# A decoder trunk layer on eight cores: VectorE's work in another order, key and value copies moved to it, and paired GpSimd products

### Which function is being tuned?

```python
h = rms_norm(x, mix_norm_g)                     # x (2, 8192, 1024)
lru_x, lru_gate, conf_a, conf_b = split(h @ w_in, 4)
lru_x = causal_dwconv(lru_x, lru_conv_w, lru_conv_b)        # 4 taps
y_lru = rg_lru(lru_x, ...) * gelu(lru_gate)     # h_t = a_t*h_(t-1) + u_t
c = conf_a * sigmoid(conf_b)
c = silu(layer_norm(causal_dwconv(c, conf_conv_w, ...)))    # 31 taps
x = x + concat([y_lru, c]) @ w_out
h, m = rms_norm(x, xa_norm_g), rms_norm(mem, mem_norm_g)    # mem: 256 tokens
q = h @ w_q;  k, v = split(m @ w_kv, 2)         # 4 heads of 256
x = x + softmax(q k^T / 16) v @ w_o
h = rms_norm(x, ffn_norm_g)
g, u = split(h @ w_up, 2);  g = causal_dwconv(g, ...)       # 3 taps
x = x + (gelu(g) * u) @ w_down
return rms_norm(x, final_norm_g)
```

### What does the change do?

It does five things. (1) In the blocks ahead, VectorE's squares of later blocks and the products that normalise the memory (`dve_mT`) stand at other places, the latter in three parts. (2) In the own blocks, the scaling of the next block's input and the squares of the block after it, which stood among the gate copies at a block's end, stand between that block's scans; for the first own block the scaling goes ahead of the squares, and TensorE's projection `Z` of that block goes behind the sum of squares. (3) All twelve copies of keys and values are VectorE's, where ScalarE had half of them (two semaphores are renamed, not shown). (4) GpSimd's gated product takes two 128-channel groups in one instruction. (5) In attention, the sum of squares of block 2 and its factor come earlier, norm products (`dve_hn`) of blocks 2 and 3 stand between the copies of transposed probabilities, the last block's divisions come earlier, and in the FFN `dve_hn(9)` is spread over three steps.

```diff
--- before
+++ after
...
@@ -378,7 +378,8 @@
                 pe_G(h, t, 1)
                 pe_C(h, t, 3)
                 pe_G(h, t, 2)
-                pe_Z(h, n, 0)
+                if n < OWN0:
+                    pe_Z(h, n, 0)
                 pe_G(h, t, 3)
                 if t == 3:
                     h.wait_ge(s_xsm, 1)
@@ -387,6 +388,8 @@
                 if KV(t, 0) is not None:
                     pe_kv(h, KV(t, 0))
                 pe_ss(h, RS_AT(t)[0])
+                if n == OWN0:
+                    pe_Z(h, n, 0)
                 pe_Z(h, n, 1)
                 pe_Z(h, n, 2)
                 for r in RS_AT(t)[1:]:
@@ -448,15 +451,6 @@
                             h.wait_ge(s_idh, 1)
                         for k in range(8 * j, min(8 * j + 8, 31)):
                             h.activation(out=DG(3, k), in_=idh, func=AF.Copy, scale=P("ccw", k * 4 + 3)).then_inc(s_dgA, 1)
-                e = KV(t, 0)
-                if e is not None:
-                    h.wait_ge(s_kv, e + 1)
-                    if e < 8:
-                        h.activation(out=kT[:, e, :], in_=RB("kv", e)[:, 0:256], func=AF.Copy).then_inc(s_kvA, 1)
-                    else:
-                        mc, nh = (e - 8) // 2, (e - 8) % 2
-                        h.activation(out=vv[:, mc, nh * 512:(nh + 1) * 512], in_=RB("kv", e)[:, :],
-                                     func=AF.Copy).then_inc(s_kvA, 1)
                 if t < 3:
                     for n in RS_AT(t):
                         act_rs(h, n)
@@ -530,11 +526,13 @@
                 h.wait_ge(s_i, g - 1)
             h.tensor_copy(out=lxb[g % 2][:, 0:W], in_=PS[3 + g % 3][:, 0:W]).then_inc(s_lxb, 1)
 
-        def dve_hT(h, t):
+        def dve_hT(h, t, part=range(4)):
+            if t >= NT:
+                return
             W = TW[t]
             h.wait_ge(s_rsb, t + 1)
             h.wait_ge(s_xsq, 4 * t + 4)
-            for i in range(4):
+            for i in part:
                 x_ = xT[t % 3][:, 2 * i:2 * i + 2, 0:W]
                 r_ = rsb[t % 2][:, 0:W].rearrange("p (o w) -> p o w", o=1).broadcast_to([128, 2, W])
                 h.tensor_tensor(out=x_, in0=x_, in1=r_, op=ALU.mult).then_inc(s_hT, 1)
@@ -574,12 +572,13 @@
             h.tensor_copy(out=gtb[t % 2][:, j, 0:W], in_=RB("gate", q)[:, 0:W]).then_inc(s_gc, 1)
 
         def dve_kv(h, e):
+            done = s_kvE if e % 2 == 0 else s_kvO
             h.wait_ge(s_kv, e + 1)
             if e < 8:
-                h.tensor_copy(out=kT[:, e, :], in_=RB("kv", e)[:, 0:256]).then_inc(s_kvD, 1)
+                h.tensor_copy(out=kT[:, e, :], in_=RB("kv", e)[:, 0:256]).then_inc(done, 1)
             else:
                 mc, nh = (e - 8) // 2, (e - 8) % 2
-                h.tensor_copy(out=vv[:, mc, nh * 512:(nh + 1) * 512], in_=RB("kv", e)[:, :]).then_inc(s_kvD, 1)
+                h.tensor_copy(out=vv[:, mc, nh * 512:(nh + 1) * 512], in_=RB("kv", e)[:, :]).then_inc(done, 1)
 
 
         NX = lambda t: t + 2 if t < 2 else t + 3
@@ -588,6 +587,12 @@
             h.wait_ge(d_win1, 96)
             h.tensor_scalar(out=WIN[:, k, 512:2048], in0=WIN[:, k, 512:2048], scalar1=P("g1", k), scalar2=None,
                             op0=ALU.mult).then_inc(s_wgD, 1)
+
+        def dve_mT(h, ks):
+            h.wait_ge(s_rsm, 1)
+            for k in ks:
+                h.scalar_tensor_tensor(out=mT[:, k, :], in0=mT0[:, k, :], scalar=P("gm", k), in1=rsm[:, :],
+                                       op0=ALU.mult, op1=ALU.mult).then_inc(s_mT, 1)
 
         def dve_lru(h):
             dve_zx(h, 0, 0)
@@ -605,12 +610,18 @@
                     dve_cin(h, t, 0)
                     dve_st(h, t, 1)
                     dve_lx(h, t, 3)
+                    dve_xsq(h, t + 2, 0)
+                    dve_xsq(h, t + 2, 1)
                     dve_scan(h, t - 1, 1)
                     dve_cin(h, t, 1)
                     dve_st(h, t, 2)
+                    dve_xsq(h, t + 2, 2)
+                    dve_xsq(h, t + 2, 3)
                     dve_scan(h, t - 1, 2)
+                    dve_hT(h, t + 1, (0, 1))
                     dve_st(h, t, 3)
                     dve_cin(h, t, 2)
+                    dve_hT(h, t + 1, (2, 3))
                     dve_cin(h, t, 3)
                     dve_scan(h, t - 1, 3)
                     if n == NT:
@@ -627,12 +638,7 @@
                     dve_zx(h, n, 3)
                     dve_gc(h, n, 1)
                     dve_gc(h, n, 2)
-                    if n + 1 < NT:
-                        dve_hT(h, n + 1)
                     dve_gc(h, n, 3)
-                    if t + 3 < NT:
-                        for i in range(4):
-                            dve_xsq(h, t + 3, i)
                     continue
                 nx = NX(t)
                 dve_st(h, t, 0)
@@ -645,15 +651,17 @@
                 if t == 0:
                     dve_xsq(h, 1, 2)
                     dve_xsq(h, 1, 3)
+                elif n < OWN0:
+                    dve_xsq(h, NX(t - 1), 2)
+                    dve_xsq(h, NX(t - 1), 3)
                 else:
-                    for i in (range(4) if t - 1 == 2 else (2, 3)):
-                        dve_xsq(h, NX(t - 1), i)
-                if n == OWN0:
                     dve_hT(h, OWN0)
-                if 7 <= t - 1 <= 10:
+                if t == 4:
+                    dve_mT(h, range(3))
+                if 7 <= t - 1 < 10:
                     dve_wg(h, 2 * t - 15)
                 dve_scan(h, t - 1, 0)
-                if t > 2:
+                if 2 < t and n < OWN0:
                     dve_zx(h, n, 0)
                 dve_st(h, t, 2)
                 dve_scan(h, t - 1, 1)
@@ -664,8 +672,16 @@
                 elif n < OWN0:
                     dve_xsq(h, nx, 0)
                     dve_xsq(h, nx, 1)
-                if t <= 2:
+                else:
+                    dve_xsq(h, NX(t - 1), 2)
+                    dve_xsq(h, NX(t - 1), 3)
+                    dve_wg(h, 7)
+                if t == 4:
+                    dve_mT(h, range(3, 6))
+                if t <= 2 or n == OWN0:
                     dve_zx(h, n, 0)
+                if KV(t, 0) is not None:
+                    dve_kv(h, KV(t, 0))
                 dve_zx(h, n, 1)
                 dve_scan(h, t - 1, 2)
                 dve_scan(h, t - 1, 3)
@@ -673,11 +689,11 @@
                     h.wait_ge(d_mem, 16)
                     h.tensor_tensor(out=xsqm[:, :, :], in0=mT0[:, :, :], in1=mT0[:, :, :], op=ALU.mult).then_inc(s_xsm, 1)
                 if t == 4:
-                    h.wait_ge(s_rsm, 1)
-                    for k in range(8):
-                        h.scalar_tensor_tensor(out=mT[:, k, :], in0=mT0[:, k, :], scalar=P("gm", k), in1=rsm[:, :],
-                                               op0=ALU.mult, op1=ALU.mult).then_inc(s_mT, 1)
+                    dve_mT(h, range(6, 8))
                 dve_lx(h, n, 0)
+                if t == 2:
+                    dve_xsq(h, nx, 0)
+                    dve_xsq(h, nx, 1)
                 dve_zx(h, n, 2)
                 if 7 <= t <= 10:
                     dve_wg(h, 2 * t - 14)
@@ -686,12 +702,8 @@
                 if KV(t, 1) is not None:
                     dve_kv(h, KV(t, 1))
                 if n == OWN0:
-                    for j in range(3):
+                    for j in range(4):
                         dve_gc(h, n, j)
-                    dve_hT(h, n + 1)
-                    dve_gc(h, n, 3)
-                    for i in range(4):
-                        dve_xsq(h, nx, i)
             for j in range(4):
                 dve_scan(h, NT - 1, j)
 
@@ -708,13 +720,13 @@
 
         def pool_u(h, t):
             W = TW[t]
-            for j in range(4):
+            for j in (0, 2):
                 h.wait_ge(s_sq, t + 1)
                 if t == OWN0:
                     h.wait_ge(s_sqh, 1)
-                h.wait_ge(s_st, 4 * t + j + 1)
-                h.tensor_tensor(out=tib[t % 2][:, j, 0:W], in0=tib[t % 2][:, j, 0:W], in1=omb[:, j, 0:W],
-                                op=ALU.mult).then_inc(s_u, 1)
+                h.wait_ge(s_st, 4 * t + j + 2)
+                h.tensor_tensor(out=tib[t % 2][:, j:j + 2, 0:W], in0=tib[t % 2][:, j:j + 2, 0:W],
+                                in1=omb[:, j:j + 2, 0:W], op=ALU.mult).then_inc(s_u, 2)
 
         def pool_lru(h):
             for t in range(NT):
@@ -988,8 +1000,8 @@
                 h.wait_ge(s_pT, 4 * u + hh - 1)
             elif hh == 0:
                 h.wait_ge(s_xadd, 40)
-            if hh < 2 and u > 0:
-                h.wait_ge(s_lnn, ((0, 0), (4, 3), (6, 5), (6, 7), (6, 8))[u][hh])
+            if hh < 2:
+                h.wait_ge(s_lnn, ((2, 3), (4, 3), (6, 5), (6, 7), (6, 8))[u][hh])
             for mc in range(2):
                 for b in range(4):
                     cnt, off = BCNT[b], BOFF[b]
@@ -1022,7 +1034,10 @@
             pe_outp(h, 4, range(4))
             pe_S(h, 0, (2, 3))
             pe_outp(h, 4, range(4, 8))
-            pe_q(h, 1, range(8))
```

(45 more changed lines are left out.)

### What did one profiled run look like?

The page is one execution under the profiler, slowest core; times in us unless marked ns, Lnnn a source line. Parts: engine busy times, 40 slices in busy tenths (PEclk is TensorE's granted clock), DMA queues, the critical chain, the costliest instruction groups (busy, mean ns, idle before and its releaser), DMA issues.

```text
span 1331.9 us, 21798 instructions; the slowest of 8 cores (1325.6 to 1331.9 us)
## 1 busy us (share of the span) xinstructions
PE 1225.8 (92%) x6760; PEld 647.1 (49%) x6760; DVE 853.8 (64%) x1544; ACT 654.0 (49%) x1093; POOL 266.1 (20%) x341
## 2 busy tenths in 40 slices
PE   2889899899999999998889998999999999999993
PEld 1333344344444555555555654555555555555552
DVE  4678888876675434435667776666666666666654
ACT  1789899766557434424455553222222222222554
POOL 3233443222255200010120110010010100100594
PEclk9999999899999999999999999999999999999997
DMA  9768783302100580071000462015060150600138
GB/s 121 100 104 116 93 118 43 47 4 32 18 1 1 93 224 1 1 104 24 0 1 1 57 97 38 1 17 79 1 95 2 13 83 1 87 10 1 42 64 148
DMA packets 56559, 69.46 MB, mean 52 GB/s; under 512 B 1920, under 2 KB 49152, under 8 KB 56448
## 3 DMA queue, kind: packets, MB, share of 16 engines
q0 software_dynamic: 45664, 51.13, 28.1%
q1 hardware_dynamic: 10784, 16.95, 5.6%
HBM read 110.80 MB, written 8.39 MB: 89 GB/s over the span
## 4 chain that ended last, share of the span: by engine, by line
PE 79%; DVE 9%; issue 4%; ACT 4%; DMA 2%; DVEq 0%; POOL 0%; ACTq 0%; POOLq 0%
PE ps L181 77%; DMA WS<-w_in 2%; DVE mx L1121 2%; PE ps L287 1%; DVE RX L496 1%; DVE RX L511 1%; DVE RX L523 1%; DVE XTB L540 1%; PE ps L291 1%; DVE XTB L1215 1%; ACT RX L427 1%; PE ps L996 1%; ACT WS L450 1%; DVE RX L1140 1%; ACT L799 0%
## 5 line engine op out<-in xcount | busy, mean ns | idle before, releaser
L181 PE MATMUL ps<-WS 128*128 128x410 bf16 (+1 forms) x1398 | 256.5, 338 | 6.9 <-DVE XTB L1061 3.4
L181 PE MATMUL ps<-WS,XTB 128*128 128x410 bf16 x1270 | 244.4, 339 | 9.5 <-DVE RX L1375 3.5
L1322 ACT ACTIVATE KVR<-ps,pvs 128x410 f32<-128x410 f32 x120 | 83.0, 692 | 288.4 <-PE ps L181 288.4
L181 PE MATMUL ps<-XTB,WS 128*128 128x416 bf16 (+2 forms) x1024 | 214.3, 361 | 7.4 <-DVE XTB L540 5.9
L181 PEld LDWEIGHTS ps<-WS 128*128 128x128 bf16 x1398 | 135.8, 98 | 116.0 <-issue 10.8
L181 PE MATMUL ps<-MIXR,WS 128*128 128x410 bf16 (+2 forms) x992 | 185.5, 333 | 0.5 <-DVE RX L911 0.5
L181 PEld LDWEIGHTS ps<-WS,XTB 128*128 128x128 bf16 x1270 | 123.8, 98 | 111.9 <-issue 16.7
L181 PE MATMUL ps<-TMP,WS 128*128 128x410 bf16 (+1 forms) x864 | 164.9, 337 | 3.0 <-DVE RX L1140 3.0
L181 PEld LDWEIGHTS ps<-XTB,WS 128*128 128x128 bf16 x1024 | 98.6, 99 | 108.1 <-issue 23.9
L1368 DVE TENSOR_TENSOR WS<-KVR,ps 128x410 bf16<-128x410 f32 x120 | 68.9, 575 | 108.1 <-ACT KVR L1327 108.1
L1375 DVE TENSOR_TENSOR RX<-ps,RX 128x410 f32<-128x410 f32 x240 | 131.2, 577 | 8.9 <-PE ps L181 6.7
(11 more groups left out here) (159 smaller groups left out, 1426.0 us busy)
## 6 DMA issues: line engine op xcount, KB each, us to landing
WS<-w_up POOLq DMA_DIRECT2D x24, 512.0 KB, 11.9
XTB<-xT POOLq DMA_DIRECT2D x22, 512.0 KB, 9.9
RX<-xT SPq DMA_DIRECT2D x5, 1640.0 KB, 22.7
y<-RX SPq DMA_DIRECT2D x16, 410.0 KB, 6.5
XTB<-w_down POOLq DMA_DIRECT2D x6, 1024.0 KB, 20.7
XTB<-xT POOLq DMA_DIRECT2D x10, 416.0 KB, 8.9
WS<-w_in POOLq DMA_DIRECT2D x8, 512.0 KB, 9.4
WS<-w_kv POOLq DMA_DIRECT2D x4, 1024.0 KB, 12.0
```

Of the source, the lines that this page charges most:

```text
L181: ins = h.matmul(out, l, r, start=(i == 0), stop=(i == len(pairs) - 1))
L1322: h.activation(out=acc[k % 4], in_=PS[k % 3][:, 2:2 + TU], func=AF.Identity, scale=P("fcw", 48 + hc), bias=P("fcb", hc)).then_inc(s_aff, 1)
```

### What were the times without the change?

| | before |
| --- | --- |
| time, median of 3 | 1332.23 us |
| profiled execution: its own time / span of the slowest core | 1333.42 us / 1331.9 us |
| spans of the 8 cores | 1325.6 to 1331.9 us |
| granted clock of the cores | 0.980 to 0.983 |
| TensorE busy | 1225.8 us (92%) |
| VectorE busy | 853.8 us (64%) |
| ScalarE busy | 654.0 us (49%) |
| GpSimd busy | 266.1 us (20%) |
| chain that ended last, by engine | PE 79%, DVE 9%, issue 4%, ACT 4%, DMA 2% |

### What happened to the run time?

Change in run time: +0.30%.

The changed kernel takes 1336.68 us (median of 6 runs, 1336.09 to 1339.03) against 1332.11 us for the kernel before in the same rounds: 1.0030 times as long (95% interval 1.0017 to 1.0043), about 4.5 us slower. The profiled execution took 1336.09 us, with a span of 1334.6 us on its slowest core, core 7 (before: 1333.42 and 1331.9 us).

A forecast was written before the change was run, and what follows sets the result against it. TensorE was taken to bound the kernel, busy 92% of the span. Minus 2.5 us (memory), minus 4 (last blocks), plus 1.5 (change-over), minus 5 (attention) make minus 10; about 1 us of clock more gives 1321 us, 1312 to 1330.

The forecast's parts named there:

- copies of keys and values and paired gated products move nothing: First stage: TensorE has no waits from 150 to 200 us where the copies sit, and gated products' scans come late; no gain.
- Splitting the eight norm products of the memory gains 2.5 us: Ahead of the cast: split three, three, two, TensorE's 3.27 us wait should fall under 1 us; minus 2.5 us.
- The last blocks gain 4 us: Last blocks: waits of 1.92 and 0.50 us go, next projection waits about 1.5 us; net about 1 us a block.
- the change-over costs 1.5 us: Change to the last blocks: the 5.90 us wait stays, as the sum of squares waits for later squares; plus 1.5 us.
- Attention gains 5 us: Attention: three waits mostly go, norm products between the first block's copies give back 2 us; net minus 5 us.
- The 2.40 us wait for the scaled input: Attention: TensorE's wait of 2.40 us for the scaled input should mostly go.
- The 2.76 us one for the transposed probabilities: Attention: TensorE's wait of 2.76 us for transposed probabilities should mostly go.
- The 2.3 us wait before the last block's transposes: Attention, ahead of the last block's transposes: a wait of 2.3 us should mostly go.
- the norm products between the first block's copies, charged at 2 us: First attention block: norm products placed between the copies give back 2 us of attention's gain.
- Fewer stalls give back 1 us of clock: Clock, at 0.93 from 650 to 700 us: fewer stalls should give back about 1 us.
- The strongest way to the other side: VectorE late in the last blocks, 1337 us: Last blocks: VectorE late, TensorE waits 3 us or more instead of 2.4, longer change-over stalls; 1337 us; slower given 0.08.

### Why the prediction of 1321 us was wrong

The forecast was 1321 us (1312 to 1330), 11 us faster. Measured: 1336.68 against 1332.11 us, 1.0030 times as long (1.0017 to 1.0043). **The main cause is that in the first attention block VectorE's norm products, which have two inputs in SBUF, now run beside GpSimd's squares, and the two hold each other up.** A pair of them takes 1.92 us instead of 1.19, TensorE waits 5.6 us over the block's four heads and the scores behind, and then runs for a while at the lower clock. With attention's order put back alone the kernel took 1332.3 to 1335.7 us (median 1333.9, where the kernel before had 1332.3 in the same rounds). With the change kept and only GpSimd's squares delayed past that block it took 1327.8 to 1332.7 us (median 1330.8), and the attention stretch, from the last gate product of the first stage to the last block's transposes, fell from 360.2 to 353.5 us (356.2 before the change). The same delay in the kernel before gained nothing (356.4 to 357.1 us).

- *TensorE bounds the kernel; copies of keys and values and paired gated products move nothing.* The stretch from 150 to 200 us stayed nearly full (49.05 of 50 us busy, 49.74 before). But the five blocks from 6 to 10, in which most keys and values are made, took 91.7 us on all six cores whose gate products are all on record, 90.1 before (91.0 on one): 1.6 us more, put at nothing. With the gated products single again they still took 91.7 us, and the kernel 1335.98 to 1337.82 us, so the pairing is no clear gain or loss. The copies were not tried alone, and what makes the 1.6 us stays open.
- *Splitting the eight norm products of the memory gains 2.5 us.* This step failed. They were costed at the 0.4 us each that they took alone, without asking what GpSimd does at the new place. On four of eight cores one of the last two started 0.58 us ahead of GpSimd's gated products and took 5.52 us; on core 7 TensorE waited 8.33 us (3.27 before), and ran behind it at a clock at which ten products took 4.31 us, 2.63 before. On the other four cores the wait was 1.95 to 2.25 us, still more than the forecast of under 1 us. With the two moved ahead of two scans none took over 0.49 us on any core, but TensorE waited 3.27 us on five of them, as before the change, and the two blocks around the norm products took 43.4 to 44.2 us, 43.4 to 43.9 before. So the gain was not there even without the meeting.
- *The last blocks gain 4 us, the change-over costs 1.5 us.* The waits changed as foreseen, the sizes did not, and that their sum came out right is in part luck. The waits for the product behind the gate copies (8.1 us in four) went and four of up to 2.0 us (6.6 us in all) for the scaled input came. The first four own blocks took 123.3 us on five of these six cores, 130.0 before, a gain of 6.7 us. At the change-over a wait of 5.9 us became 7.4, now for the squares, and the block took 2.2 us more. With the 1.6 us lost just ahead, the stretch from the first key/value product to the last gate took 270.0 to 271.5 us, 272.7 to 273.4 before: 1.5 to 2.9 us gained, where 2.5 was forecast. The stalls ahead of it took this back: with attention put back the median is 1.6 us above the kernel before.
- *Attention gains 5 us.* This is the step that decided the sign. The 2.40 us wait for the scaled input did go. The 2.76 us one for the transposed probabilities did not: it became four of 0.64 to 1.01 us, 3.5 us together, the last of them for GpSimd's squares. What this wait was made of was not asked: in the kernel before, four norm products ahead of the copy already took 3.53 us beside GpSimd's squares, and 2.30 where GpSimd was idle. Moved between the copies they meet the squares again (1.92 us a pair), and from the second block's first transposes to its output projection it took 13.3 us on seven cores, where it had taken 12.0 on seven. The 2.3 us wait before the last block's transposes did not go either: 1.96 us of it stayed. And the norm products between the first block's copies, charged at 2 us, cost 5.9 us: from the block's first transposes to the next scores took 11.33 us, against 5.48 us before (6.86 less 1.38 for the sum of squares that stood there). With GpSimd's squares out of the way it took 8.02 us, 2.5 us more than before, so the 2 us were nearly right for VectorE alone and the meeting made the rest, 3.3 us. The low clock behind it cost 1.7 us more up to this block's output projection, and 1.7 in the second block.
- *Fewer stalls give back 1 us of clock.* The other way round: the granted clock fell from 0.97 to 0.83 in 100 to 150 us and from 0.93 to 0.90 in 650 to 700 us (core 7), each behind a longer stall.
- *The strongest way to the other side: VectorE late in the last blocks, 1337 us.* The time is near it, the reason is not: the last blocks gained.

The Trainium skill, in the page "SBUF — State Buffer", section "🔬 SBUF: two separate sides", says that VectorE and GpSimd share one pair of ports and that "The shared pair is an exclusive lock, not a bandwidth split", taken by a VectorE instruction with two SBUF inputs against a GpSimd one that reads SBUF. The traces here agree in kind: all instructions that were held (norm products, scans) have two SBUF inputs, and the copies from PSUM between them did not stretch (0.57 us, 0.58 before). By that page whichever starts first gets the pair, and the loser waits for that instruction. Here a product that had started 0.58 us ahead waited through a whole run of four single products (5.8 us, where one takes about 1.2 us), and the measurement decides.

What stays open: why a norm product waits for GpSimd's whole run in the first stage but is only stretched, turn by turn, beside the squares in attention; why none was held in the kernel before, where two started 0.6 and 0.2 us ahead of GpSimd's run on every core; and what the first stage would bring with no meeting at all, since moving the norm products there made a new one.

### What carries over to other kernels?

Before moving a VectorE instruction with two inputs in SBUF, look up what GpSimd runs at the new place, and cost it with that beside it and not at its duration alone. The trace of the kernel before can show the price: compare the same instruction beside GpSimd's work and away from it (here four norm products in 3.53 and in 2.30 us). It can be cheaper to move GpSimd's work instead: one added wait won back 6.7 us of attention here. When such instructions on two engines start within a microsecond or two of each other, look at all cores, since they can meet on some and miss on others, and the slowest sets the time.

### What did the runs show that was not expected?

- A 0.48 us VectorE product that started 0.58 us ahead of a run of GpSimd products took 5.52 us (two paired ones) and 5.8 us (four single ones): cutting GpSimd's work smaller did not let VectorE in.
- The same program stalled on four of eight cores in the profiled execution of the changed kernel (3, 5, 6, 7) and, with attention put back and the first stage the same, on five (0, 3, 4, 5, 7). On the stalled cores GpSimd began 0.58 us after VectorE's pair of products, on the others 1.6 to 2.0 us after it: some 1 us in how two engines stand to each other went with over 5 us. The distance alone does not decide it, as 0.6 us did no harm in the kernel before.
- A core that was late lost less at the end. In the changed kernel core 7 came to its last FFN addition 8.2 us later than before (1320.4 against 1312.2 us), but its span grew by 2.7 us only. The tail behind that addition took 14.2 us, against 19.7 before; on the other cores of the changed kernel it took 15.6 to 17.7 us.
